# Building the token lists of a mixture-of-experts layer: indirect scatters replaced by one-hot products

**Profile.** One profiled execution on the slowest core, in us unless ns is written; L12 is line 12 of the kernel. 1 busy time (PEld: TensorE's weight loads), 2 busy tenths in 40 slices (PEclk: granted clock), 3 DMA queues, 4 the chain that ended last, 5 costly groups with the idle time before them and its releaser, 6 DMA issues.

```text
span 1189.4 us, 11194 instructions
## 1 busy us (share of the span) xinstructions
PE 1045.4 (88%) x3607; PEld 499.8 (42%) x3607; DVE 429.6 (36%) x983; ACT 168.7 (14%) x413; POOL 348.4 (29%) x471
## 2 busy tenths in 40 slices
PE   5999998989897887947999999989989988699875
PEld 3444745464655554412333443334333322233332
DVE  0502337546453537742232223222232321132248
ACT  1100113223221111000111111111111101011200
POOL 1200000000000001556445544535544442344401
PEclk9999996989998899987999999999999999799978
DMA  8600035000005206014999999999999999999395
GB/s 313 259 1 0 1 141 222 1 1 1 1 1 230 107 18 248 1 43 180 411 398 413 413 411 409 415 404 376 407 411 393 353 392 415 386 365 411 124 404 231
DMA packets 60211, 288.77 MB, mean 243 GB/s; under 512 B 16276, under 2 KB 17356, under 8 KB 33792
## 3 DMA queue, kind: packets, MB, share of 16 engines
q1 hardware_dynamic: 39248, 251.12, 52.7%
q0 software_dynamic: 18672, 35.78, 8.1%
q10 hardware_dynamic: 2240, 1.22, 0.4%
HBM read 277.49 MB, written 29.95 MB: 258 GB/s over the span
## 4 chain that ended last, share of the span: by engine, by line
PE 72%; DVE 10%; DMA 8%; issue 5%; POOL 4%; ACT 1%; SPq 0%; POOLq 0%; DVEq 0%; ACTq 0%
PE bank L1660 27%; PE bank L1370 19%; PE bank L1632 13%; PE bank L1525 5%; PE bank L1375 4%; DMA expert_slots<-in_exp_w_down 4%; POOL token_list L684 2%; DMA expert_slots<-in_exp_w_up 2%; PE bank L1479 1%; DVE ln_stats L1075 1%; DMA residual<-in_x 1%; POOL rsqrt_io L640 1%; PE bank L1692 1%; PE bank L1463 1%; DVE max_sum L1017 1%
## 5 line engine op out<-in xcount | busy, mean ns | idle before, releaser
L1660 PE MATMUL bank<-expert_slots,proj 128*64 128x512 f32 (+1 forms) x1088 | 365.6, 619 | 40.8 <-issue 20.5
L700 POOL DMA_INDIRECT proj<-h_rows,idx_col x208 | 211.0, 1014 | 90.8 <-issue 50.7
L1660 PEld LDWEIGHTS bank<-expert_slots,proj 128*64 128x64 f32 (+1 forms) x1088 | 133.0, 165 | 236.9 <-issue 233.4
L1632 PE MATMUL bank<-expert_slots,proj 128*64 128x512 f32 (+1 forms) x544 | 182.0, 609 | 13.4 <-issue 11.1
L640 POOL TENSOR_TENSOR rsqrt_io<-rsqrt_io,minus_half 128x1 f32<-128x1 f32 (+2 forms) x20 | 21.1, 1057 | 472.1 <-DVE rsqrt_io L1079 243.7
L1370 PE MATMUL bank<-expert_slots,act_transposed 128*128 128x512 f32 (+2 forms) x344 | 142.5, 572 | 0.0
L1136 DVE TENSOR_TENSOR proj<-proj,bank 128x256 f32<-128x256 f32 x53 | 22.3, 421 | 280.4 <-ACT proj L830 280.1
L1632 PEld LDWEIGHTS bank<-expert_slots,proj 128*64 128x64 f32 (+1 forms) x544 | 65.6, 163 | 121.5 <-issue 118.2
L1295 DVE STREAM_TRANSPOSE proj<-proj 128x1024 f32<-128x1024 f32 x50 | 101.0, 2020 | 11.3 <-DMA proj<-h_rows,idx_col 11.3
L1370 PEld LDWEIGHTS bank<-expert_slots,act_transposed 128*128 128x128 f32 x344 | 65.0, 190 | 71.8 <-issue 71.2
L758 ACT ACTIVATE proj<-bank 128x256 f32<-128x256 f32 (+4 forms) x109 | 44.9, 412 | 319.0 <-PE bank L1375 237.6
(11 more groups left out here) (242 smaller groups left out, 831.4 us busy)
## 6 DMA issues: line engine op xcount, KB each, us to landing
expert_slots<-in_exp_w_gate SPq DMA_DIRECT2D x64, 1024.0 KB, 12.1
expert_slots<-in_exp_w_up SPq DMA_DIRECT2D x64, 1024.0 KB, 19.1
expert_slots<-in_exp_w_down SPq DMA_DIRECT2D x64, 1024.0 KB, 22.2
expert_slots<-y_rows SPq DMA_DIRECT2D x8, 2048.0 KB, 20.7
expert_slots<-in_w_in SPq DMA_DIRECT2D x3, 2048.0 KB, 20.3
weights<-in_w_o SPq DMA_DIRECT2D x1, 4096.0 KB, 13.7
proj<-h_rows,idx_col POOLq DMA_INDIRECT x208, 7.1
residual<-in_x SPq DMA_DIRECT2D x4, 512.0 KB, 14.1
```

The source lines that it names most:

```text
L700: pool.indirect_dma_start(out=XG[p][:, g * 256:(g + 1) * 256], out_offset=None, in_=h2_rows.rearrange("t (q d) -> (t q) d", q=4), in_offse ...
L1632: last = nc.tensor.matmul(y_banks(b)[i][r, :], HT[b % 2][:, c, r], SLOTS[w][1][:, c, i * 512:(i + 1) * 512], start=(c == 0), stop=(c == 1))
L1660: last = nc.tensor.matmul(banks[b % 2][r, :], XGT[at(b)][:, c, r], SLOTS[w][0][:, :, c, :], start=(c == 0), stop=(c == NC - 1))
```

**Starting point.**

| | us |
|---|---|
| time, median of 3 (lowest to highest) | 1189.07 (1188.62 to 1189.85) |
| the profiled execution's own time | 1191.18 |
| its span | 1189.4 |
| PE busy in the span | 1045.4 (88%) |
| DVE (VectorE) busy | 429.6 (36%) |
| POOL (GpSimd) busy | 348.4 (29%) |
| POOL `token_list` scatters on the chain that ended last | 2% of the span |

**Computes.**

```python
def moe_ffn(x, router_w, router_bias, w_gate, w_up, w_down, sh_gate, sh_up, sh_down):
    t = x.reshape(B * S, D)
    scores = jax.nn.sigmoid(t @ router_w)
    ...
    out = (silu(t @ sh_gate) * (t @ sh_up)) @ sh_down
    for e in range(N_EXPERTS):
        h = silu(t @ w_gate[e]) * (t @ w_up[e])
        out = out + gates[:, e:e + 1] * (h @ w_down[e])
```

**Modification.**

`token_list` and its scatters, the reload and `empty_list` are gone. VectorE builds, for each of the 32 (tile, choice) columns, a one-hot of the slot (`PLACE1`, 128 wide) and a one-hot of the item (`ITEM1`), the latter once times the token's number in its tile and once times the choice's row number; PE multiplies and sums them into a list of rows. Four small f32 products then spread the list over the partitions in the form that the gathers need. Row numbers of `y_rows` are now `choice * 512 + token` in place of `token * 8 + choice`. The order of VectorE's work around the shared expert changes, as do the places where engines wait for `counts_ready`; fixed items take their indices straight from the lists.

```diff
-NO_TOKEN = 1 << 15
+NO_ROW = 2 * SEQ * TOP_K
...
+        PLACE1 = PF[:, 0:2048].bitcast(BF16).rearrange("p (j i) -> p j i", i=P)
+        ITEM1 = PF[:, 2048:2048 + NT * TOP_K * LIST_COLS].bitcast(BF16).rearrange("p (j v n) -> p j v n", v=2, n=LIST_COLS)
...
 # SyncE
-            sp.wait_ge(listed, 16 * NT * TOP_K)
-            for q in range(4):
-                sp.dma_start(lists[32 * q:32 * q + 32, :, :], token_list.rearrange("(g i n) o -> i g (n o)", g=4, i=32)
-                             ).then_inc(lists_in, 16)
-            sp.dma_start(choices, token_list.rearrange("(i n) o -> i (n o)", i=P)).then_inc(lists_in, 16)
...
-                rows = y_rows[t * P * TOP_K:(t + 1) * P * TOP_K, :].rearrange("(p k) d -> p k d", k=TOP_K)
+                rows = y_rows.rearrange("(k t p) d -> t p k d", k=TOP_K, t=NT)[t]
...
 # GpSimd
+            pool.tensor_copy(QUARTER1, ident[:, :].rearrange("p (g i) -> p g i", g=4).unsqueeze(2).to_broadcast([P, 4, 4, 32])
+                             ).then_inc(quarters_ready, 1)
+            pool.wait_ge(list_done, 1)
             for i in range(3):
                 pool.memset(XG[i], 0.0).then_inc(xg_zero, 1)
-            pool.wait_ge(list_filled, 16)
-            pool.wait_ge(spos_ready, 1)
-            for j in range(NT * TOP_K):
-                pool.indirect_dma_start(
-                    out=token_list, out_offset=bass.IndirectOffsetOnAxis(ap=spos_u[:, j:j + 1], axis=0),
-                    in_=choice_id[:, j:j + 1], in_offset=None,
-                    bounds_check=P * LIST_COLS - 1, oob_is_err=False).then_inc(listed, 16)
             pool.wait_ge(lists_ready, 1)
...
             def gather(col, p):
-                pool.tensor_copy(idx_col[:, p, :], lists[:, :, bass.ds(col, 1)].rearrange("p g o -> p (g o)")
-                                 ).then_inc(idx_ready, 1)
-                pool.wait_ge(idx_ready, 1)
-                pool.sem_clear(idx_ready)
+                if isinstance(col, int):
+                    at = [lists[:, g, col:col + 1] for g in range(4)]
+                else:
...
-            pool.wait_ge(counts_ready, 1)
             for b in range(3):
                 gather(b, b)
...
 # VectorE
+            def place_onehots():
+                step(dve.tensor_tensor(PLACE1, R8[:, 11, :].unsqueeze(2).to_broadcast([P, n_choice, P]),
+                                       e_row[:, :].unsqueeze(1).to_broadcast([P, n_choice, P]), ALU.is_equal))
+
+            def item_onehots():
+                shape = [P, n_choice, LIST_COLS]
+                step(dve.tensor_copy(by_rank, banks[6][:, 2 * N_EXP:3 * N_EXP]))
+                step(dve.tensor_tensor(ITEM1[:, :, 0, :], R8[:, 10, :].unsqueeze(2).to_broadcast(shape),
+                                       e_row[:, 0:LIST_COLS].unsqueeze(1).to_broadcast(shape), ALU.is_equal))
+                step(dve.tensor_tensor(ITEM1[:, :, 1, :], ITEM1[:, :, 0, :],
+                                       choice_row[:, :].unsqueeze(2).to_broadcast(shape), ALU.mult))
+                dve.tensor_scalar(ITEM1[:, :, 0, :], ITEM1[:, :, 0, :], token_col[:, 0:1], None, ALU.mult
+                                  ).then_inc(onehots_ready, 1)
+
+            def list_copy():
+                dve.wait_ge(list_done, 1)
+                step(dve.tensor_scalar(choices_f, banks[6][:, 0:LIST_COLS], float(NO_ROW), None, ALU.add))
+                dve.tensor_tensor(choices_f, choices_f, banks[6][:, LIST_COLS:2 * LIST_COLS], ALU.add
+                                  ).then_inc(list_copied, 1)
+
+            def list_quarters():
+                dve.wait_ge(list_copied, 1)
+                step(dve.tensor_copy(choices, choices_f))
+                dve.wait_ge(lists_done, 1)
+                step(dve.tensor_copy(lists, banks[6][:, 0:4 * LIST_COLS].rearrange("p (g n) -> p g n", g=4)))
+                step(dve.tensor_scalar(lists[:, :, :], lists[:, :, :], NO_ROW | (SEQ - 1), 2, ALU.bitwise_and,
+                                       ALU.logical_shift_left))
+                dve.tensor_scalar(lists[:, :, :], lists[:, :, :], quarter[:, 0:1], None, ALU.add).then_inc(lists_ready, 1)
...
             def xg_transpose(s, p, uses):
                 dve.wait_ge(xg_in[p], uses * 64)
-                dve.wait_ge(gu_done, s + 3)
+                if not isinstance(s, int) or s >= 3:
+                    dve.wait_ge(gu_done, s + 2)
...
-            for q in range(NT):
-                if q:
-                    hidden(q, q)
-                    shared_add(q - 1)
-                if q == NT - 3:
-                    item_counts()
-                elif q == NT - 2:
-                    gate_of_choices()
-            shared_add(NT - 1)
-            dve.wait_ge(lists_in, 80)
-            ...
+            place_onehots()
+            hidden(1, 1)
+            item_onehots()
+            shared_add(0)
+            hidden(2, 2)
+            list_copy()
+            shared_add(1)
+            list_quarters()
+            hidden(3, 3)
+            item_counts()
+            shared_add(2)
+            shared_add(3)
             xg_transpose(0, 0, 1)
...
             def stretch(s, k, n, at, uses):
...
                     if b:
                         y_copy(s, b - 1, at(b - 1), uses(k, b - 1))
+                    if isinstance(s, int) and 1 <= b <= NT:
+                        gate_of_choices(b - 1)
...
 # TensorE
+            def list_products():
+                pe.wait_ge(onehots_ready, 1)
+                product(banks[6][:, 0:2 * LIST_COLS],
+                        [(PLACE1[:, j, :], ITEM1[:, j, :, :].rearrange("p v n -> p (v n)")) for j in range(NT * TOP_K)]
+                        ).then_inc(list_done, 1)
+
+            def list_quarters():
+                pe.wait_ge(list_copied, 1)
+                pe.wait_ge(quarters_ready, 1)
+                for g in range(4):
+                    last = nc.tensor.matmul(banks[6][:, g * LIST_COLS:(g + 1) * LIST_COLS],
+                                            QUARTER1[:, g, :, :].rearrange("p q i -> p (q i)"), choices_f,
+                                            start=True, stop=True)
+                last.then_inc(lists_done, 1)
...
+            down(0, 0, SHARED[1])
+            shared_gate_up(2)
+            h_transpose(1, 1)
+            pe.wait_ge(ranks_used, 1)
+            down(1, 1, SHARED[1])
+            list_products()
+            shared_gate_up(3, list_quarters)
+            h_transpose(2, 2)
+            pe.wait_ge(sh_added, 2)
+            down(2, 2, SHARED[1])
+            h_transpose(3, 3)
+            pe.wait_ge(sh_added, 4)
+            down(3, 3, SHARED[1])
```

More of the change, by code:

```diff
@@ L127, in build @@
     y_rows = nc.dram_tensor("y_rows", (SEQ * TOP_K, D), F32, kind="Internal").ap()
-    token_list = nc.dram_tensor("token_list", (P * LIST_COLS, 1), U32, kind="Internal").ap()
     ctx = ExitStack()
@@ L170, in build @@
         rbias = sb("router_bias", [P, N_EXP])
-        e_row = sb("expert_no", [P, N_EXP])
+        e_row = sb("count_up", [P, P])
         e_colb = sb("expert_no_column", [N_EXP, P], BF16)
@@ L174, in build @@
         iota_i = sb("iota_i", [P, N_EXP], I32)
-        choice_id = sb("choice_id", [P, NT * TOP_K], U32)
-        empty_list = sb("empty_list", [P, LIST_COLS], U32)
+        choice_row = sb("choice_row", [P, NT * TOP_K])
+        token_col = sb("token_in_tile", [P, 1])
         idx_col = sb("idx_col", [P, 3, 4], U32)
@@ L182, in build @@
         pos_u = cos_flat[:, 0:32].bitcast(U32)
-        spos_u = sin_flat[:, 0:32].bitcast(U32)
         gk = sin_flat[:, 32:64]
@@ L198, in build @@
         choices = MKV[:, 832:832 + LIST_COLS].bitcast(U32)
+        choices_f = MKV[:, 832 + LIST_COLS:832 + 2 * LIST_COLS]
         selb = MKV[:, 1408:1536].bitcast(BF16).rearrange("p (t e) -> p t e", t=NT)
@@ L237, in build @@
         PF = PR[:, :, :].rearrange("p t n -> p (t n)")
+        PLACE1 = PF[:, 0:2048].bitcast(BF16).rearrange("p (j i) -> p j i", i=P)
+        ITEM1 = PF[:, 2048:2048 + NT * TOP_K * LIST_COLS].bitcast(BF16).rearrange("p (j v n) -> p j v n", v=2, n=LIST_COLS)
+        QUARTER1 = PF[:, 5376:5888].rearrange("p (g q i) -> p g q i", g=4, q=4)
         XG = [PF[:, i * 1024:i * 1024 + 1024] for i in range(3)]
@@ L283, in build @@
         sel_ready, rank_done = sem("selection_ready"), sem("rank_done")
-        spos_ready, counts_ready, list_filled, listed, lists_in, lists_ready = (
-            sem("list_places_ready"), sem("counts_ready"), sem("list_filled"), sem("listed"), sem("lists_in"),
-            sem("lists_ready"))
+        ranks_used, counts_ready, onehots_ready, list_done, list_copied, lists_done, lists_ready = (
+            sem("ranks_used"), sem("counts_ready"), sem("onehots_ready"), sem("list_done"), sem("list_copied"),
+            sem("lists_done"), sem("lists_ready"))
+        quarters_ready = sem("quarters_ready")
         kp_rotated = sem("k_pe_rotated")
@@ L616, in _ @@
                                     base=0, pattern=[[1, N_GRP], [-1, N_GRP]], channel_multiplier=0))
```

(102 more changed lines are left out.)

**Predicted.** The prediction took the building of the token lists to bound the kernel before the first expert item. Starting that item at 530.2 instead of 543.1 us saves 12.9: 1189.1 - 12.9 = 1176.2, predicted 1176 us, range 1170 to 1183.

**After the run.** The kernel now needs 1.3% less time.

The changed kernel takes 1173.85 us (median of 4 runs, 1171.68 to 1175.21) against 1188.84 us for the kernel before beside it: ratio 0.9873, 95% interval 0.9854 to 0.9893, so 15.0 us faster, with 12.7 to 17.4 us in the interval. The profiled execution of the changed kernel took 1171.68 us, span 1169.9 us; it is the fastest of the four, and the profiled execution before (1191.18 us) is slower than the median beside it by 2.3 us. So the two profiles lie 19.5 us apart and the medians 15.0.

What follows compares the result with a forecast made beforehand.

Steps and rivals of the forecast that it cites:

- the wait for the lists set the start of the experts: Before the first expert item: PE idles 19.88 us for the token lists; without that chain it starts 12.9 us earlier.
- VectorE's new work would fit: Around the shared expert: one-hot work takes some 13 us of VectorE, at most 21, mostly where it waited for PE.
- the gain is not all paid out: Before the first item: 12.1 us of item counts, two additions and a transpose on VectorE follow; start at about 530.2.
- The sum: Whole kernel: 1189.1 us less the first item's 12.9 us earlier start gives 1176.2 us.
- the end follows the start one for one: Expert loop: weights wait for items to free slots, so PE and weight stream both move by the same 12.9 us.
- new row numbers could cost 16 us in the read-back: Tail: y rows read in 4 KB pieces, not 16 KB runs, stretch eight reads 16 us, giving 1192; chance of slower 0.04.

**Why the prediction was right.**

The change is 15.0 us faster where 13 were forecast (1176 predicted, 1173.85 measured). The main cause of the gain is that the first expert item no longer waits for 32 indirect scatters issued one after another by POOL, 1.28 us apart, and for the list's way through memory. With the scatters put back, and VectorE's long instructions cut so that they did not hold POOL up, the kernel took 1187.25 us, 0.9986 of the kernel before: 13.4 of the 15.0 us were gone again. That kernel did not read the list back, but cleared the gather buffers behind the scatters, 2.76 us that the kernel before did not pay there. So the run shows that the late start costs the gain; how it splits between the scatters' issue (about 8 of 13 us) and the way through memory (about 5) is an estimate from the rows.

- That the wait for the lists set the start of the experts: right. PE's idle time before the first item fell from 19.88 to 8.83 us. From the second shared gate/up product to the first item it was 65.70 us before and 52.64 after, 13.06 us less; 12.9 were forecast. That these agree to 0.2 us is in part luck. The second gate/up product took 8.64 us in the profile of the changed kernel, at a granted clock of 0.82, and 10.07 to 10.11 us at 0.70 in four other kernels with the same PE code there. In one of them, which differs from it only in index copies on POOL, the stretch was 54.05 us, 11.65 less than before.
- That VectorE's new work would fit: right. The four one-hot instructions took 11.8 us where 13 had been taken, because the last one ran 2,912 elements in 0.99 us where the two others of that size needed 3.19. PE reached the list products only at 498.78 us, 4.2 us after the one-hots were ready, so even the 13 us would not have held it up. The Trainium skill, "VectorE: DVE Perf Modes", section "Rules for kernel authors", gives bf16 copies and scalar operations on dense data in SBUF four times the rate, and operations on two tensors twice. For the scalar operation this trace shows 3.2 times. The product of two tensors got nothing (3.19 us, as the compare of f32 inputs), but one of its operands was f32, so it does not test the other figure.
- That the gain is not all paid out, because the item counts now stand on VectorE between the lists and the first transpose: right. The first gather was issued 22.5 us earlier and PE started 13.1 us earlier. (The time 533.50 that the prediction gave for the first gather before is that of its index copy; the gather was issued at 534.53. The sum does not use it.) The counts ended at 522.24 us, the two shared additions and the first transpose followed at once, and PE started at 527.12. With the counts moved into VectorE's waits for PE the first item came about 5.3 us earlier still and the kernel took 1169.14 us, where the changed kernel takes 1173.85.
- That the end follows the start one for one: right to within 3.5 us between the two profiles. In seven kernels the first item started anywhere from 523.96 to 545.54 us, and from there to the end it took between 639.9 and 646.3 us. The reason that was given, that the weight slots are refilled only as items free them, was not tested by itself; in both profiles the DMA engines are busy all the time in the loop, at 400 GB/s.
- That new row numbers could cost 16 us in the read-back: they cost nothing that shows. With the numbering alone changed the kernel took 1190.55 us, ratio 1.001 (0.9994 to 1.0026), and the tail behind the last product was 64.45 us, as before.
- Left out of the sum: the stage in front of the change was 2.9 us shorter in the profile after, and the loop 3.1 us. In the stage in front, between 200 and 300 us, the granted clock was 0.91 in the profile before and 0.98 in the profile after; the attention code there is the same, and in the other kernels with the changed code the start of the second gate/up lay at 475.2 to 476.8 us, with a clock of 0.93 to 0.95 in those 100 us. What decides the clock there was not tried. The loop varied by 2.5 us between kernels with the same loop. These parts, 6.4 us with the tail, are why the profiles lie 19.5 us apart. The profile before is 2.3 us slower than its median and the one after 2.2 us faster, which is the 4.5 us between 19.5 and 15.0. They may also hold the 2 us by which the median gain exceeds the forecast; its interval, 12.7 to 17.4 us, holds the forecast 12.9 as well.

**What to carry to other kernels.**

A small table scattered by many indirect DMAs costs their issue, 1.28 us each here, not their bytes: gathers of 1 KB for each partition were issued 1.31 us apart, scatters of 4 bytes 1.28. One-hot products that PE does in 2.73 us, with 11.8 us of VectorE where it had room, can replace 41 us of scatters. When the releaser of a wait is taken away, list what else must happen before the waiting engine can start. Here a gather issued 22.5 us earlier gave 13.1 us, because 12 us of bookkeeping on VectorE became the next releaser, and moving that into waits which the same engine already had gave about 5.3 us more. Do not run long VectorE instructions with two inputs in SBUF beside indirect DMAs issued by POOL; if it must be, cut them. With the scatters back, cutting brought the kernel from 1193.87 to 1187.25 us, although VectorE was then busy for 4.1 us longer. Compare a single profile with a forecast only after asking at what clock it ran: here one product took 8.64 or 10.1 us with the same code.

**What the runs showed of the hardware.**

- An indirect DMA issued by POOL stood still while a long VectorE instruction with two SBUF inputs ran: 4.43, 3.43 and 3.20 us instead of 0.97, ending 0.9 to 1.1 us after instructions of 4.42, 3.19 and 3.19 us. With those instructions cut in eight it took 0.98 to 1.42 us, though VectorE was busy for longer. Beside a transpose of 2.01 us, which has one input, it took 1.00 us. The Trainium skill, "SBUF — State Buffer", section "SBUF: two separate sides", says that a VectorE instruction with two SBUF inputs and a GpSimd one that reads SBUF take their shared port pair as an exclusive lock for the whole instruction, and that the later one blocks. These traces agree: the scatters read their offsets from SBUF, the cut instructions last 0.6 to 0.7 us each, and the transpose, with one input, left the gather alone. No run changed the number of inputs alone.
- After an idle time of 3.5 us PE ran its first 48 expert matmuls in 10.52 us at a granted clock of 1.00; after 8.8 us idle in 13.00 us at 0.80 and in 12.04 us at 0.87; after 19.88 us in 13.20 us at 0.79; after 24.15 us in 12.90 us at 0.81. A clock of 0.5 in these units is the lower of its two levels, 1.2 of 2.4 GHz. A longer idle time did not cost more than a middle one; the shortest cost nothing. In the profile of the kernel with the counts moved that made the loop another 2.5 us shorter.
